# Logits of split fp32 operands from two products: query halves stacked on the partitions, keys held twice

### What is the reference?

```python
def dsa_attend(qa, qi, wi, ka, va, ki, valid, topk):
    s = jnp.einsum('bqhd,bld->bqhl', qi, ki)
    score = jnp.einsum('bqhl,bqh->bql', jax.nn.relu(s), wi) * IDX_SCALE
    score = jnp.where(valid[None], score, -jnp.inf)
    top_s, top_i = lax.top_k(score, topk)
    ...
    logits = jnp.einsum('bqkgd,bqjkd->bqkgj', qg, kg) * ATTN_SCALE
    p = jax.nn.softmax(jnp.where(sel_ok, logits, -jnp.inf), axis=-1)
    ...

def diff_attend(qb, kb, vb, valid, lam, lam_init):
    logits = jnp.einsum('bqhcd,blhcd->bhcql', qb, kb) * ATTN_SCALE
    p = jax.nn.softmax(jnp.where(valid, logits, -jnp.inf), axis=-1)
    a = p[:, :, 0] - lam * p[:, :, 1]
    ...
```

### Which lines change?

The high part of one head's query goes on 64 of the partitions and its low part on the other 64; the keys of that head are held on both. One matmul against the keys' high part then gives high by high plus low by high, and a second one against the keys' low part gives high by low, and low by low too. ScalarE writes the high part of a query tile into both heads' tiles, VectorE the low part into a tile of its own (`ql`), and GpSimd issues four moves of 32 partitions that put the low parts in their places. Keys of B and A come by two loads of cached keys and eight moves of 32 partitions, issued by SyncE in the order of the weight loads; the mask is gone. The indexer's one key set is on both halves of the partitions already. The splits of the first key tile of B and its first query stand together, key splits are put one unit earlier, and a few filler chunks change places.

```diff
@@ -79,8 +79,8 @@
 
 
 GATES = [(name, d) for d in range(KC) for name in ("ga", "gb")]
-FILL_B = [("qb", 1), *GATES[0:2], ("kb", 2), ("qb", 2), *GATES[2:4], ("kb", 3), ("qb", 3), *GATES[4:7],
-          ("ka", 0), ("qa", 0), *GATES[7:9]]
+FILL_B = [("qb", 1), *GATES[0:2], ("kb", 2), ("qb", 2), *GATES[2:4], ("kb", 3), ("qb", 3), *GATES[4:6],
+          ("ka", 0), ("qa", 0), *GATES[6:9]]
 FILL_A = [("qa", 1), GATES[9], ("qa", 2), GATES[10], ("qa", 3), *GATES[11:16]]
 
 
@@ -116,6 +116,8 @@
 ROPE_AT = {c: i for i, c in enumerate(ROPES)}
 KTILES = [c for c in ROPES if c[0][0] == "k"]
 KT_AT = {c: i for i, c in enumerate(KTILES)}
+QTILES = [c for c in ROPES if c[0][0] == "q"]
+QT_AT = {c: i for i, c in enumerate(QTILES)}
 N_KI = ROPE_AT[("qi", 3)] + 1
 N_VEC = ROPE_AT[("qb", 0)] + 1
 
@@ -132,11 +134,11 @@
 def schedule():
 
     s = []
-    def project(c, values=()):
+    def project(c, values=(), split=None):
 
         s.extend([("part", AT[c], 0, KC)] * (AT[c] >= N_FIRST) + [("end", AT[c])] + [("vsplit", k) for k in values])
         if ROPE_AT[c] < N_VEC:
-            s.extend([("split", AT[c]), ("hi", AT[c])])
+            s.extend([("split", AT[x]) for x in ((c,) if split is None else split)] + [("hi", AT[c])])
 
     for c, values in zip(ROPES[:N_KI], ((4, 5), (6, 7), (), (), ())):
         project(c, values)
@@ -155,8 +157,8 @@
         if t != 1:
             s += [("idx", t, h) for h in range(IH)] + [("idxmask", t)]
         topk(2)
-    project(("kb", 0))
-    project(("qb", 0))
+    project(("kb", 0), split=())
+    project(("qb", 0), split=(("kb", 0), ("qb", 0)))
     topk(3)
     project(("kb", 1))
 
@@ -178,7 +180,7 @@
     def split_period(c, u):
 
         name, j = CH[c]
-        return min(u + 3, 5 * (4 * (name[1] == "a") + j) - 1 - (name == "ka"))
+        return min(u + (2 if name[0] == "k" else 3), 5 * (4 * (name[1] == "a") + j) - 2)
 
     for u in range(NU + 3):
         for x in fill[u]:
@@ -194,8 +196,8 @@
     turns = []
     for u in range(NU + 3):
         if u == 0:
-            s += fill[0][:3]
-            fill[0] = fill[0][3:]
+            s += fill[0][:5]
+            fill[0] = fill[0][5:]
         cut = (len(fill[u]) + 1) // 2
         if u < NU:
             s += [("qk", u)]
...
@@ -308,13 +310,16 @@
         A1 = A0 + KC * T * 4 * 1 + 2 * FC * T * 4
         assert A1 <= nc.sbuf_usable_end, (A1, nc.sbuf_usable_end)
 
-        qi_h, n = sb("qi_h", [P, 4, T], F32R, A0)
-        qi_l, n = sb("qi_l", [P, 4, T], F32R, n)
+        qi, n = sb("qi", [P, 2, 4, T], F32R, A0)
         oT, _ = sb("oT", [P, KC, T], F32, A0)
-        ki, e = sb("ki", [P, 2, 2, KEYS], F32R, n)
+        ki, off_ki = sb("ki", [P, 2, KEYS], F32R, n)
+        ki_f, _ = sb("ki_f", [P, KEYS], F32, off_ki - KEYS * 4)
+        e = off_ki + 2 * KEYS * 4
         ob, off_gz1 = sb("ob", [P, 20, P], F32, n)
+        kz0_f, _ = sb("kz0_f", [P, 2, KEYS], F32, e + 2 * KEYS * 4)
         kz0, n = sb("kz0", [P, 2, 2, KEYS], F32R, e)
         off_k1 = n
+        kz1_f, _ = sb("kz1_f", [P, 2, KEYS], F32, n + 2 * KEYS * 4)
         kz1, n = sb("kz1", [P, 2, 2, KEYS], F32R, n)
         off_q0 = n
         q0, n = sb("q0", [P, 2, T], F32R, n)
@@ -334,7 +339,8 @@
         z, n = sb("z", [P, T], F32, n)
         zc, n = sb("zc", [P, T], F32, n)
         zs, n = sb("zs", [P, T], F32, n)
-        ro, n = sb("ro", [P, 2, KEYS], F32, n)
+        ro, n = sb("ro", [P, 2, T], F32, n)
+        ql, n = sb("ql", [P, T], F32R, n)
         on, n = sb("on", [P, P], F32, n)
         gz = [sb("gz0", [P, T], F32, n)[0], sb("gz1", [P, T], F32, off_gz1)[0]]
         assert n + T * 4 <= nc.sbuf_usable_end, (n, nc.sbuf_usable_end)
...
@@ -477,7 +483,8 @@
         rawa_in = [sem(f"rawa_in{i}") for i in range(RAW_A)]
         x_in = [sem(f"x_in{i}") for i in range(2)]
         down_in = [sem(f"down_in{i}") for i in range(2)]
-        cache_in = [sem(f"cache_in{i}") for i in range(len(KTILES))]
+        keys_in = [sem(f"keys_in{i}") for i in range(len(KTILES))]
+        q_moved = sem("q_moved")
         k_out = [sem(f"k_out{i}") for i in range(len(KTILES))]
         vp_out, vs_out = sem("vp_out"), sem("vs_out")
         y_out = sem("y_out")
@@ -707,18 +714,25 @@
                 eng.wait_ge(rope_lo, r - 1)
                 if ROPES[r - 2] in KT_AT:
                     eng.wait_ge(k_out[KT_AT[ROPES[r - 2]]], 16)
-            eng.tensor_tensor(ro[:, r % 2, PAST:KEYS], zc[:, :], zs[:, :], ALU.add).then_inc(rope_o, 1)
+            eng.tensor_tensor(ro[:, r % 2, :], zc[:, :], zs[:, :], ALU.add).then_inc(rope_o, 1)
 
         def kz_of(c):
             name, j = c
-            return ki if name == "ki" else (kz1 if name == "kb" and j % 2 else kz0)
-
-        def q_of(c):
+            return (kz1, kz1_f) if name == "kb" and j % 2 else (kz0, kz0_f)
+
+        def q_of(c, m):
+
             name, j = c
             if name == "qi":
-                return qi_h[:, j, :], qi_l[:, j, :]
-            t = q1 if j % 2 else q0
-            return t[:, 0, :], t[:, 1, :]
+                return qi[:, m, j, :]
+            return (q1 if j % 2 else q0)[:, m, :]
+
+        def wait_moved(eng, c):
+
+            eng.wait_ge(q_moved, 16 * 4 * (QT_AT[c] + 1))
+
+        def quarter(i):
+            return slice(32 * i, 32 * i + 32)
 
         def q_scale(c):
 
@@ -787,15 +801,18 @@
                     sp.wait_ge(out_sem, 16 * (d + 1))
                 sp.dma_start(gates[d % 2][:, :, :], g_raw[d]).then_inc(g_in[d % 2], 16)
 
-            def load_keys(k):
-
-                r = ROPE_AT[k]
-                if r >= 2:
-                    sp.wait_ge(rope_hi, r - 1)
-                    sp.wait_ge(rope_lo, r - 1)
-                    if ROPES[r - 2] in KT_AT:
-                        sp.wait_ge(k_out[KT_AT[ROPES[r - 2]]], 16)
-                sp.dma_start(ro[:, r % 2, 0:PAST], a["cache_k"][KT_AT[k]]).then_inc(cache_in[KT_AT[k]], 16)
+            def both_keys(c):
+
+                r, i = ROPE_AT[c], KT_AT[c]
+                dst = kz_of(c)[1]
+                rope_dst_free(sp, c)
+                for m in range(2):
+                    sp.dma_start(dst[:, m, 0:PAST], a["cache_k"][i, m]).then_inc(keys_in[i], 16)
+                sp.wait_ge(rope_o, r + 1)
+                for b in range(4):
+                    for m in range(2):
+                        sp.dma_start(dst[quarter(b), m, PAST:KEYS], ro[quarter(b // 2 * 2 + m), r % 2, :])\
+                            .then_inc(keys_in[i], 16)
 
             for h in range(2):
                 sp.dma_start(xt[:, 4 * h:4 * h + 4, :], a["xT"][:, 4 * h:4 * h + 4, :]).then_inc(x_in[h], 16)
@@ -811,9 +828,12 @@
             sp.wait_ge(ada_used, N_ADA0)
             for k in range(RAW_V):
                 load_v(k)
-            load_keys(KTILES[0])
+            sp.dma_start(ki_f[:, 0:PAST], a["cache_k"][0, 0]).then_inc(keys_in[0], 16)
             for c in range(RAW, C_OUT + 10):
                 load(c)
+                x = c - 5
+                if KTILES[0] != CH[min(x, C_OUT - 1)] and x < C_OUT and CH[x] in KT_AT:
+                    both_keys(CH[x])
                 if c == RAW:
                     for k in range(RAW_V, KC):
                         load_v(k)
@@ -838,8 +858,6 @@
                     load_ada(RAW_A - 3 + 2 * i)
                     if i < KC - 1:
                         load_gates(i + 1)
-                if c - 2 > AT[KTILES[0]] and c - 2 < C_OUT and CH[c - 2] in KT_AT:
-                    load_keys(CH[c - 2])
 
             wait_used(sp, AT[("gb", KC - 1)])
             for h in range(2):
...
@@ -972,17 +990,24 @@
                 name = CH[c]
                 r = ROPE_AT[name]
                 act.wait_ge(rope_o, r + 1)
-                rope_dst_free(act, name)
                 if name in KT_AT:
                     k = KT_AT[name]
-                    act.dma_start(o["kT"][k], ro[:, r % 2, PAST:KEYS]).then_inc(k_out[k], 16)
-                    act.wait_ge(cache_in[k], 16)
-                    dst = kz_of(name)
+                    act.dma_start(o["kT"][k], ro[:, r % 2, :]).then_inc(k_out[k], 16)
+                    if k == 0:
+                        act.activation(ki[:, 0, PAST:KEYS], ro[:, r % 2, :], ACT.Copy)
+                        act.wait_ge(keys_in[k], 16)
+                        act.activation(ki[:, 0, 0:PAST], ki_f[:, 0:PAST], ACT.Copy).then_inc(rope_hi, 1)
+                    else:
+                        act.wait_ge(keys_in[k], 16 * 10)
+                        kz, kf = kz_of(name)
+                        for m in range(2):
+                            ins = act.activation(kz[:, 0, m, :], kf[:, m, :], ACT.Copy)
+                        ins.then_inc(rope_hi, 1)
+                else:
+                    rope_dst_free(act, name)
                     for m in range(2):
-                        ins = act.activation(dst[:, 0, m, :], ro[:, r % 2, :], ACT.Copy, scale=hmask[:, m:m + 1])
+                        ins = act.activation(q_of(name, m), ro[:, r % 2, :], ACT.Copy, scale=q_scale(name))
```

(70 more changed lines are left out.)

### What does the profiler show before the change?

How to read it: one execution, slowest core, us unless ns; L and a number is a source line. 1 busy time by engine, 2 the same in 40 slices (tenths; PEclk the granted TensorE clock), 3 DMA queues, 4 the chain that set the end, 5 groups by cost and what they waited for, 6 DMA issues and landing times. The chain is left out here.

```text
span 972.2 us, 17664 instructions
## 1 busy us (share of the span) xinstructions
PE 924.9 (95%) x6864; PEld 877.0 (90%) x6864; DVE 583.5 (60%) x1107; ACT 462.0 (48%) x889; POOL 340.0 (35%) x193
## 2 busy tenths in 40 slices
PE   4899999999999999999999999999999999999995
PEld 1688898899998999988888889999999999999995
DVE  5767559897975333243300589999999999200006
ACT  4655334556467555353333674544454547322121
POOL 2031005556363322134444241333333331544450
PEclk9899999999999999999999999999999999999998
DMA  9831013331421013157865501332222322222202
GB/s 364 316 126 49 8 67 97 104 108 62 124 91 68 23 56 128 62 215 278 313 215 177 181 1 44 113 105 87 88 88 91 112 90 90 64 86 90 91 30 98
DMA packets 35619, 111.84 MB, mean 115 GB/s; under 512 B 4240, under 2 KB 9360, under 8 KB 35280
## 3 DMA queue, kind: packets, MB, share of 16 engines
q1 hardware_dynamic: 31152, 102.48, 30.9%
q10 hardware_dynamic: 4112, 6.93, 1.9%
q0 software_dynamic: 272, 1.31, 0.3%
HBM read 100.38 MB, written 10.32 MB: 114 GB/s over the span
## 5 line engine op out<-in xcount | busy, mean ns | idle before, releaser
L1321 POOL TENSOR_TENSOR wlo<-raw,whi 128x1024 fp32r<-128x1024 f32 x53 | 133.1, 2511 | 229.4 <-ACT whi L888 220.1
L1983 PE MATMUL pj<-hh,whi 128*128 128x288 f32 x544 | 124.9, 311 | 5.5 <-ACT zs L969 2.5
L1983 PE MATMUL pj<-hh,wlo 128*128 128x288 f32 x544 | 117.2, 297 | 0.0
L1983 PE MATMUL pj<-hl,whi 128*128 128x288 f32 x544 | 117.0, 297 | 0.0
L1378 POOL TENSOR_TENSOR op_lo<-ssum,op_hi 128x512 fp32r<-128x512 f32 x40 | 53.8, 1366 | 148.5 <-PE pj L2237 131.8
L1983 PEld LDWEIGHTS pj<-hh,whi 128*128 128x128 f32 x544 | 87.4, 192 | 8.3 <-issue 3.5
L1983 PEld LDWEIGHTS pj<-hl,whi 128*128 128x128 f32 x544 | 88.2, 190 | 0.0
L1983 PEld LDWEIGHTS pj<-hh,wlo 128*128 128x128 f32 x544 | 88.1, 190 | 0.0
L1209 ACT ACTIVATE op_hi<-ssum 128x512 fp32r<-128x512 f32 x80 | 50.2, 628 | 72.1 <-DVE ssum L1712 54.4
L1921 DVE RECIPROCAL rstd<-rms 128x288 f32<-128x288 f32 x2 | 3.9, 1953 | 122.3 <-ACT rms L1143 122.3
L1387 POOL TENSOR_TENSOR dlo<-rawd,dhi 128x1408 fp32r<-128x1408 f32 x14 | 46.6, 3328 | 84.4 <-ACT dhi L1269 84.4
(11 more groups left out here) (300 smaller groups left out, 2797.0 us busy)
## 6 DMA issues: line engine op xcount, KB each, us to landing
raw<-in_w_s SPq DMA_DIRECT2D x54, 512.0 KB, 4.3
sraw<-in_w_s SPq DMA_DIRECT2D x40, 512.0 KB, 4.3
rawa<-in_w_ada SPq DMA_DIRECT2D x32, 512.0 KB, 6.1
rawd<-in_w_d SPq DMA_DIRECT2D x16, 704.0 KB, 4.1
raw<-in_w_ada SPq DMA_DIRECT2D x16, 512.0 KB, 10.2
g_raw<-gz ACTq DMA_DIRECT2D x16, 288.0 KB, 2.1
gate<-g_raw SPq DMA_DIRECT2D x8, 576.0 KB, 3.8
rawv<-in_w_v SPq DMA_DIRECT2D x8, 324.0 KB, 4.9
```

Source lines behind the costliest of these rows:

```text
L1321: pool.tensor_tensor(rest, raw_of(c), whole.bitcast(F32), ALU.subtract).then_inc(w_lo, 1)
L1983: ins = mm(pj[tile % 2][:, h, 0:HALF], w[:, slot(c), b:b + P], x[:, kc, h * HALF:(h + 1) * HALF], start=(kc == first and w is whi and x is ...
```

### How fast was the old version?

| what | us |
|---|---|
| median of three runs | 974.98 |
| span of the profiled execution | 972.2 |
| TensorE busy in the span | 924.9 |
| VectorE, ScalarE, GpSimd busy in the span | 583.5, 462.0, 340.0 |
| TensorE busy in 200:240, 240:280, 280:320, 320:360, 360:400 | 40.00, 40.00, 38.52, 39.34, 39.86 |
| VectorE busy in the same | 33.67, 33.86, 25.87, 13.88, 12.29 |
| ScalarE busy in the same | 25.59, 22.29, 26.22, 21.34, 21.91 |
| GpSimd busy in the same | 23.59, 19.58, 16.71, 11.17, 11.31 |
| indexer's logits, first and last matmul start | 82.7 to 122.7 |
| attention's logits, first and last matmul start | 151.4 to 397.9 |
| TensorE idle until the indexer's relu (L1056), 4 times | 2.1 |
| cached keys, 128 KB, issue to landing, median | 2.0 |
| new keys to memory, 288 KB, issue to landing, median | 2.1 |

### What happened to the run time?

The edit cost 1.1% of the run time.

The changed kernel takes 985.45 us (983.64 to 985.97, 4 runs) where the kernel before takes 974.51 us: 1.011 times as long, with a 95% interval of 1.0098 to 1.0122. It is 11 us slower, against a forecast of 8 us faster, and lies outside the range.

A forecast was written before the change was run, and what follows sets the result against it. The prediction took TensorE to bound the kernel where the change acts. Its terms, 12.7 us (attention units) + 1 (indexer) - 5 (waiting once) - 1 (ScalarE held up), made about 8 us less: 967 us, range 959 to 976.

The forecast's parts named there:

- the gain at 13.7 us: Products left out: 12.7 us less in the attention units and 1 us less in the indexer.
- the cost at 6: Added moves: 5 us of waiting once at the start of attention, and 1 us of ScalarE held up by key moves later.
- TensorE bounds the kernel where the change acts: From 200 to 400 us TensorE is busy 38.5 to 40.0 us per 40, so a logit product that goes shortens the span.
- the 80 lost products of the attention units: Attention units: 32 products of 256 keys and 16 each of 320, 384 and 512, valued at their pitch, 12.7 us.
- The indexer's small part: Indexer: 32 products fewer gain 1 us, as VectorE's sum per head takes hardly less than TensorE's three products.
- Most tiles are split two or three units ahead, which covers this: Most tiles: splitting ahead of use covers the landing of key moves, 2.0 to 2.1 us, except at the start of attention.
- 1 us in all: After the start of attention: ScalarE held up by key moves, 1 us.
- 5 us of waiting once: Start of attention: keys' low part ahead of query 0's and four moves behind it, some 4 to 5 us, counted as 5.
- The strongest way to the other side: In-order engines: 12 query and 4 key tiles each make TensorE wait 1.3 us, 21 us in all, about 982 us; slower 0.16.

### Why was the prediction wrong?

**The main cause.** The change takes a product off TensorE and pays for it with moves between partitions, and every engine works through one list in order, so each engine that issues or awaits a move holds up the work behind it. The forecast put the gain at 13.7 us and the cost at 6. Each difference here is taken against the kernel before on the same chip (974.51 us beside the change's 985.45, 974.12 or 974.99 beside the others). Taken alone from the changed kernel, the query moves cost 9.3 us (975.74 us without them), the key moves 6.6 us (979.30 us), and the place of one query split, put a unit earlier to make room for its move, 3.4 us (981.67 us): 19.3 us, each known to some 2 us. With all three gone the same two-product kernel takes 964.50 us, 21.4 us less than the change. What the change pays is thus about 21 us in place of 6, and what it gains without that is 10.5 us in place of 13.7. The cost is the larger error.

**"TensorE bounds the kernel where the change acts": half right.** The forecast read that from the busy shares between 200 and 400 us, and valued the 80 lost products of the attention units at the distance of their starts, 12.7 us, plus 1 us in the indexer. With the kernel before left as it was but for that product, 6.1 us were gained (968.02 against 974.12; 7.6 us by the spans of the profiled executions, of which that without the product was the fastest of its four). Units of 512 and 384 keys shrank by the full product (4.89 to 4.42 us); A's units of 256 keys stayed at 5.45 and 5.8 us, since there ScalarE's copies of the transposes were the limit already: the transposes behind the logits started 1.03 us behind the first logit product with six products between and 1.02 us behind it with four, and the time of the products left out became waiting (in all, 3.2 us at 9 times in place of 1.4 us at 2). Of A's units of 320 keys only one of three gained the product (6.41 to 6.12 us), another took 5.03 and 5.02 us. A share of 39.3 to 39.9 us in 40 doesn't say that the second longest chain is far behind. The indexer's small part was right: it gained 0.4 us, since VectorE's sum per head sets the pace there. The forecast called that sum "hardly less" than three products; at 752 ns against 0.69 us it was more.

**"Most tiles are split two or three units ahead, which covers this": wrong, the step that failed most.** The moves were priced by their landing (2.0 to 2.1 us) towards the product that reads them. Three costs of another kind were put at 1 us in all:

- *GpSimd's order, ahead of the indexer.* Issuing four moves takes GpSimd 1.98 us, and the next weight's split stands behind them. It then ran beside VectorE's first product of the rotation, which took 3.14 us in place of 1.11. The query chunks recurred every 8.9 us in place of 6.27, and the indexer's logits started at 87.9 us in place of 82.5. Without the query moves the distance was 6.85 us and the start 81.7 us. With the weight split ahead of the moves alone, the rotation took 0.75 to 1.1 us again, but the distance was still 7.5 to 8.1 us, since VectorE then waited 2.7 to 4.9 us until the one tile of low parts was free. So order and latency share this cost, and turning the order round gave back 1.5 us (983.57 us), which is not clear of the noise.
- *VectorE and ScalarE behind the key moves.* SyncE took 5.0 us to issue the eight moves of one key tile, a time that the forecast's 2.0 to 2.1 us per transfer leaves out. ScalarE and VectorE stand in their order until the last has landed. At three key tiles TensorE waited 1.3, 0.6 and 0.9 us for VectorE's scaling of a unit's output, which stood behind the keys' low part.
- *The earlier split.* VectorE idled 5.26 us ahead of A's second query split, until ScalarE had written the high part, with the scaling of B's outputs behind it, and TensorE waited 4.3 us. With that split behind the scaling, the wait was 0.6 us. The diff showed the new place; the forecast didn't ask what stood behind it.

**"5 us of waiting once" at the start of attention: right in place and in the size of that one wait.** TensorE waited 4.4 us for the move of query 0. But the forecast held only the query move and two VectorE passes against it; ScalarE also waited 4.5 us for the key moves ahead of the query's split, and without them the first attention logits came 3.9 us earlier. From the indexer's last head to there it was 35.9 us against 29.3, of which the two blocks of filler put ahead are 1.6.

**The clock.** The forecast had no term for it. Behind a wait of 2.9 us ahead of the indexer the granted clock fell to its lower level (1.2 GHz), and products of 512 keys started 0.43 us apart in place of 0.23. The mean granted clock of the span went from 0.989 to 0.976, and with all moves out it was 0.987. From 60 to 430 us it was 0.99 before, 0.96 with the change and 0.99 with all moves out. An estimate from these means: 0.03 of 370 us is about 11 us at full clock. That is the most that the clock can account for directly in the 21 us, since TensorE also idled in these stretches; no run separates it from the waits.

**The strongest way to the other side** was named: GpSimd, ScalarE and SyncE take work in order, and with 1.3 us of waiting for each of 12 query and 4 key tiles it would be "21 us in all instead of my 6", about 982 us. Its mechanism is what happened, and 0.16 was the chance given to a slower kernel. That its 21 us meet the measured 21.4 is luck: there were 5 key tiles with moves, and the waits didn't come as a little at each tile, but as long ones at a few places (3.2 and 2.9 us ahead of the indexer's logits, 4.4 and 4.3 us later).

**What isn't settled.** How the 21.4 us divide to the last 2 us: the three single removals add up to 19.3 us. And why the kernel before without its third product took 3.5 us more than the changed kernel with all moves out (968.02 and 964.50 us, on two chips where the kernel before took 974.12 and 974.99). Their profiled executions differ by 0.5 us and can't tell, since they are the fastest of the one and the slowest of the other.

### What carries over to other kernels?

Price a move between partitions by what stands behind it on the engine that issues it and on each engine that waits for it, and not only by the path to its reader: here the reader's wait was 4.4 of about 21 us. Count the issues too: eight moves took SyncE 5.0 us before the last could land. Before counting a removed matmul at its pitch, cut it alone and look which wait fills its place; at A's units of 256 keys nothing was gained. A single buffer for the source of a move makes the move's landing part of the producer's cycle, so changing the order alone gives little back.

### What did the runs show of the hardware?

- VectorE's product of two tiles of 128x576 took 3.14 us when it was ready while GpSimd's 128x1024 subtraction was about to run or running (1.11 us with an overlap of half a us, 0.75 us with none), and ended some 0.6 us after it. In the three cases of the changed kernel VectorE's recorded start was 0.11 to 0.25 us ahead of GpSimd's. VectorE's subtraction with two inputs did the same (2.68 us in place of 0.76), and so did its product of one 128x512 tile with a factor per partition (2.89 us in place of 0.49), while a MAX8 beside GpSimd's subtraction from 164.38 to 166.77 us kept its 0.69 us.
- One issue of a move of 32 partitions (72 KB) held GpSimd for 0.49 to 0.65 us, and from issue to landing it took 2.0 us (median in the indexer) to 2.5 us (median in the attention). The key moves that SyncE issued landed after 2.1 us (median); eight of them took 4.94 to 5.03 us to issue.
